# Alternating wide and narrow matmuls in the feed-forward blocks, and moving 40 projection columns into a block of their own

## What was changed

The wide blocks go from runs (seven 512-column matmuls for each block of 128 channels, then eight of 256 columns for each, then the last 512-column one of each) to one block of channels at a time, in which each 512-column matmul is followed by the 256-column one of the same weight tile row. They now wait for the low weights at their start. In the odd stage the 40 columns of `fl` and `kr` become an F chunk of their own, padded to 128 columns; ScalarE copies the result, TensorE turns it back with two transposes, and VectorE reads it there. The `ckv` stage has 256 columns in one chunk. The list of steps of the odd stage is written anew.

```diff
@@ -63,8 +63,8 @@
     t("even_out", "even_w_out_2", 0, 0, 1024, 12, 2)
     ffn(2, "ffn_w_gate_2", "ffn_w_up_2", 0, 0, "ffn_w_down_2", 0)
     t("cq", "odd_w_in_2", 0, 1544, 512, 8, 4)
-    for k in (0, 4):
-        plan.append(("ckv", "T", "odd_w_in_2", 0, [(2056, 288), (1536, 8)], 296, 4, k))
+    plan.append(("odd", "F", "odd_w_in_2", 0, [(1536, 8), (2312, 32)], 128, 8, 0))
+    t("ckv", "odd_w_in_2", 0, 2056, 256, 8, 8)
     f("odd", "odd_w_in_2", 0, 0)
     f("odd", "odd_w_in_2", 0, 512)
     t("vf", "odd_w_in_2", 0, 1024, 512, 8, 4)
@@ -176,16 +176,16 @@
 t7.0 +h +l t7.1 +h +h e8 +l e9 +l +l e10 e11 end
 """
 ODD = """
-@cq fills head
-@ckv t0.0 t0.1 t1.0 t1.1 t2.0 t2.1 lrms0 t3.0 t3.1 t4.0 t4.1 +h t5.0 +l +h +l t5.1 t6.0 t6.1 forget t7.0 t7.1 latent0
-lrms1 +l +h fcrows f0.0 fsoft latent1 f0.1 f1.0 f1.1 fcum +l
-@vf t0.0 kcopy0 t0.1 qcopy0 latent2 t1.0 t1.1 +h t2.0 s16 s17 t2.1 t3.0 t3.1 n16 s18 s19 krope t4.0 n17 u16 t4.1
-vfcopy t5.0 t5.1 t6.0 t6.1 +l u17 n18 +h t7.0 +l t7.1 n19 f2.0 u18 f2.1 +h +h p17 +l qcopy1 u19 f3.0 f3.1
-@uq kcopy1 t0.0 t1.0 s20 +l p19 +h s21 s22 n20 n21 n22 t2.0 t3.0 queries0 t0.1 u20 t1.1 t2.1 +h t3.1 queries1 u21 +h
-@ukv s23 t0.0 +l u22 t1.0 p21 across0.0 kvs0 t0.1 across0.1 +l t1.1
-@odd_out kvs1 n23 across0.2 t0.0 u23 t0.1 across0.3 t1.0 across1.0 t1.1 +h +l across1.1 s24 s25 across1.3 t2.0
-across1.2 +l n24 s26 n25 p23 n26 u24 +h t2.1 u25 s27 rows7 n27 t3.0 p25 u26 s28 s29 n28 u27 s30 s31 e4 n29 n30 n31 p27
-u28 +l t3.1 u29 g4 u30 p29 u31 g5 e5 p31 +h e6 e7 g6 end
+@cq fills head f0.0
+@ckv t0.0 t0.1 t1.0 forget t1.1 fkcopy lrms0 fsoft t2.0 t2.1 t3.0 +l +l t3.1 t4.0 t4.1 +h t5.0 t5.1 +h latent0 t6.0
+t6.1 t7.0 latent1 t7.1 lrms1 f1.0 qcopy0 f1.1 fcum fcrows +l f2.0 +h latent2 f2.1 kcopy0
+@vf +l t0.0 t0.1 t1.0 s16 t1.1 t2.0 n16 t2.1 s17 t3.0 t3.1 t4.0 krope +h s18 t4.1 t5.0 n17 n18 t5.1 u16 s19 u17 t6.0
+t6.1 +l +h t7.0 t7.1 n19 vfcopy f3.0 p17 +l u18 f3.1 +l u19 +h qcopy1 kcopy1 f4.0 f4.1 p19 s20 +h n20 s21
+@uq t0.0 n21 +h t1.0 t2.0 s22 t3.0 +l u20 t0.1 queries0 t1.1 +h n22 queries1 t2.1 t3.1 u21 +h
+@ukv t0.0 s23 u22 kvs0 t1.0 +l n23 p21 across0.0 t0.1 across0.1 t1.1 kvs1
+@odd_out +l across0.2 t0.0 u23 t0.1 +l across0.3 +h t1.0 across1.0 t1.1 across1.1 s24 s25 t2.0 across1.3 across1.2 +l
+n24 s26 n25 n26 u24 p23 t2.1 u25 +h s27 t3.0 n27 p25 u26 s28 u27 n28 e4 s29 s30 p27 u28 rows7 n29 t3.1 g4 e5 n30 u29
+s31 g5 n31 p29 u30 u31 g6 +l p31 e6 e7 +h end
 """
 
 
@@ -485,7 +485,7 @@
     CKh, CKl = area.take([128, 2, S], F32R), area.take([128, 2, S], F32R)
     early = area_at(area.at)
     km = area.take([128, 2, 768])
-    fc, fc2 = early.take([8, S]), early.take([8, S])
+    fk, fc, fc2 = early.take([40, S]), early.take([8, S]), early.take([8, S])
     vm, vf = area.take([128, 2, 512]), area.take([128, 2, 512])
     qh, kh = area.take([66, 8, S]), area.take([66, 8, S])
     odd_mem = (area.take([128, 4, 384]), area.take([128, 4, 384]), area.take([128, 4, 8]))
@@ -541,7 +541,7 @@
     s_yt = sem("s_y_lo")
     s_lsq, s_lst, s_lpow = sem("s_latent_squared"), sem("s_latent_stats"), sem("s_latent_rsqrt")
     s_lrms, s_latm, s_lath = sem("s_latent_normed"), sem("s_latent_turned"), sem("s_latent_hi")
-    s_lat, s_fin = sem("s_latent_lo"), sem("s_forget_in")
+    s_lat, s_fk, s_fgm, s_fin = sem("s_latent_lo"), sem("s_forget_copied"), sem("s_forget_turned"), sem("s_forget_in")
     s_lf, s_fcm, s_fc = sem("s_forget_logs"), sem("s_forget_sums"), sem("s_forget_scaled")
     s_fill, s_fcq, s_fck = sem("s_odd_filled"), sem("s_q_rows_loaded"), sem("s_k_rows_loaded")
     s_qa, s_qr, s_ka, s_kva = sem("s_q_copied"), sem("s_q_roped"), sem("s_k_copied"), sem("s_mla_v_copied")
@@ -612,7 +612,7 @@
         if stage == "even":
             return (2, 3, 0, 1, 2, 3, 0, 1, 2)[n]
         if stage == "odd":
-            return (3, 2, 3, 2)[n]
+            return (5, 3, 2, 3, 2)[n]
         if n < 2:
             return 2 + n
         return 4 + 2 * (n % 2)
@@ -624,7 +624,7 @@
             return (acc_free(4, 1, 0), acc_free(4, 1, 1), (s_zs, 1), (s_zs, 2), (s_dtc, 1), (s_xcv, 1), (s_xcv, 2),
                     (s_xcv, 3), (s_xcv, 4))[n]
         if stage == "odd":
-            return ((s_lrms, 2), (s_lrms, 1), (s_qc, 1), (s_kc, 1))[n]
+            return ((s_xl, xl_at(6, 0, 1)), (s_lrms, 2), (s_lrms, 1), (s_qc, 1), (s_kc, 1))[n]
         q = int(stage[3])
         return (s_xl, xl_at(NORM_BEFORE[q], n - 2, 1)) if n < 4 else wide_at(q, n - 2)
 
@@ -662,7 +662,7 @@
     def t_cols(stage):
         if stage == "uq":
             return [(0, 384), (384, 768)]
-        return [(0, 296 if stage == "ckv" else 512)] if stage in T_BANK or stage == "z1" else [(0, 512), (512, 1024)]
+        return [(0, 256 if stage == "ckv" else 512)] if stage in T_BANK or stage == "z1" else [(0, 512), (512, 1024)]
 
     def t_bank_free(stage, t, j):
         if stage == "sc_out":
@@ -823,26 +823,17 @@
             L = wl[:, i % NLO, 0:8 * width].rearrange("p (k n) -> p k n", k=8)
             o, c = ps[:, bank, blk * S:(blk + 1) * S], slice(blk * 128, (blk + 1) * 128)
             if blk == 0:
-                pe.wait_ge(*((s_hi, split_at(i)) if stage in WIDE else (s_lo, split_at(i))))
+                pe.wait_ge(s_lo, split_at(i))
                 pe.wait_ge(*f_bank_free(stage, n))
             if stage in WIDE:
-                blocks = (blk,) if n == 2 else (0, 1) if blk == 0 else ()
-                cols = lambda m: slice(m * 128, (m + 1) * 128)
-                for m in blocks:
-                    for kt in range(7):
-                        pe.wait_ge(*x_ready(b, kt))
-                        mm(ps[:, bank + m, :], H[:, kt, cols(m)], XT[:, kt, :, :].rearrange("p c s -> p (c s)"),
-                           start=kt == 0, stop=False)
-                pe.wait_ge(s_lo, split_at(i))
-                for m in blocks:
-                    for kt in range(8):
-                        mm(ps[:, bank + m, 0:S], L[:, kt, cols(m)], XTh[:, kt, :], start=False, stop=False)
-                for m in blocks:
-                    ins = mm(ps[:, bank + m, :], H[:, 7, cols(m)], XT[:, 7, :, :].rearrange("p c s -> p (c s)"),
-                             start=False, stop=True)
-                if blocks and blocks[-1] == 1:
-                    ins.then_inc(s_f, 1)
-                return
+                o = ps[:, bank + blk, :]
+                for kt in range(8):
+                    pe.wait_ge(*x_ready(b, kt))
+                    x = XT[:, kt, :, :].rearrange("p c s -> p (c s)")
+                    if kt < 7:
+                        mm(o, H[:, kt, c], x, start=kt == 0, stop=False)
+                    ins = mm(o[:, 0:S], L[:, kt, c], XTh[:, kt, :], start=False, stop=False)
+                ins = mm(o, H[:, 7, c], x, start=False, stop=True)
             for k0 in (0, 4) if stage not in WIDE else ():
                 if k0 == 4:
                     pe.wait_ge(s_lo, split_at(i))
@@ -1068,7 +1059,7 @@
 
         def latent(k):
             bank = (7, 4, 5)[k]
-            pe.wait_ge(*((s_xl, xl_at(6, 1, 1)), (s_xl, xl_at(6, 0, 0)), (s_xl, xl_at(6, 0, 1)))[k])
+            pe.wait_ge(*((s_xl, xl_at(6, 1, 1)), (s_xl, xl_at(6, 0, 0)), (s_fk, 1))[k])
             pe.wait_ge(s_lrms, 2 if k < 2 else 4)
             for i in range(2):
                 for t in range(2):
@@ -1076,9 +1067,16 @@
                                cqkv[k // 2][t][:, tok(2 * (k % 2) + i)], ident)
             ins.then_inc(s_latm, 1)
 
+        def forget():
+            pe.wait_ge(s_fk, 1)
+            pe.wait_ge(s_xl, xl_at(6, 1, 0))
+            for t in range(2):
+                ins = turn(ps[:, 6, t * 40:t * 40 + 40], fk[:, tok(t)], ident[0:40, 0:40])
+            ins.then_inc(s_fgm, 1)
+
         def forget_sums():
             pe.wait_ge(s_lf, 1)
-            pe.wait_ge(s_xl, xl_at(6, 1, 0))
+            pe.wait_ge(s_fin, 1)
             mm(ps[0:8, 6, 0:S], lf[:, 0:8], UO, start=True, stop=False)
             mm(ps[0:8, 6, 128:S], lf[:, 8:16], U, start=False, stop=True).then_inc(s_fcm, 1)
 
@@ -1139,6 +1137,8 @@
                 even_step(*s)
             elif kind == "latent":
                 latent(*k)
+            elif kind == "forget":
+                forget()
             elif kind == "fcum":
                 forget_sums()
             elif kind == "across":
@@ -1316,12 +1316,13 @@
             if name == "lrms":
                 x, n = k[0], (512, 256)[k[0]]
                 act.wait_ge(s_t, t_end(("cq", "ckv")[x]))
-                if x:
-                    act.wait_ge(s_fin, 2)
                 for t in range(2):
                     c = 40 + 2 * x + t
                     activation(cqkv[x][t], ps[:, 2 - 2 * x + t, 0:n], ACT.Square,
                                accum_out=st[:, c:c + 1]).then_inc(s_lsq, 1)
+            elif name == "fkcopy":
+                act.wait_ge(s_f, F_AT["odd", 0])
+                copy(fk[:], ps[0:40, f_bank("odd", 0), 0:S]).then_inc(s_fk, 1)
             elif name == "latent":
```

(12 more changed lines are left out.)

## The program it belongs to

```python
def odd_mixer(x, w_in, fgate_b, q_norm_w, w_uq, kv_norm_w, w_ukv, w_out):
    b, s, _ = x.shape
    proj = x @ w_in
    cuts = np.cumsum([FOX_WIDTH, FOX_WIDTH, FOX_WIDTH, FOX_HEADS, MLA_Q_RANK, MLA_KV_RANK]).tolist()
    qf, kf, vf, fl, cq, ckv, kr = jnp.split(proj, cuts, axis=-1)
    ...
    log_f = jax.nn.log_sigmoid(fl.astype(F32) + fgate_b)
    fcum = jnp.cumsum(log_f, axis=1).transpose(0, 2, 1)
    o_fox = block_causal_attention(heads(qf, FOX_HEADS), heads(kf, FOX_HEADS), heads(vf, FOX_HEADS), fcum)
    ...
    q = heads(rms_norm(cq, q_norm_w) @ w_uq, MLA_HEADS)
    ...
    kv = heads(rms_norm(ckv, kv_norm_w) @ w_ukv, MLA_HEADS)
    k_rope = jnp.broadcast_to(rope_2(kr[:, None], pos), (b, MLA_HEADS, s, MLA_ROPE))
    ...
    return jnp.concatenate([o_fox, o_mla], axis=-1) @ w_out

def swiglu(x, w_gate, w_up, w_down):
    return (jax.nn.silu(x @ w_gate) * (x @ w_up)) @ w_down
```

## The kernel as it stood

| | before |
|---|---|
| median of 3 runs | 1220.01 us (1219.97 to 1220.04) |
| profiled execution, its time / its span | 1219.97 us / 1218.7 us |
| TensorE matmul busy | 1206.2 us (99%) |
| VectorE busy | 877.3 us (72%) |
| ScalarE busy | 644.3 us (53%) |
| GpSimd busy | 63.2 us (5%) |
| granted TensorE clock | 0.998 of full speed |
| share of TensorE in the chain that ended last | 93% |

### Profiler output for the unedited kernel

The page is one execution under the profiler, slowest core; times in us unless marked ns, Lnnn a source line. Parts: engine busy times, 40 slices in busy tenths (PEclk is TensorE's granted clock), DMA queues, the critical chain, the costliest instruction groups (busy, mean ns, idle before and its releaser), DMA issues.

```text
span 1218.7 us, 17014 instructions
## 1 busy us (share of the span) xinstructions
PE 1206.2 (99%) x6885; PEld 1043.4 (86%) x6885; DVE 877.3 (72%) x1205; ACT 644.3 (53%) x818; POOL 63.2 (5%) x84
## 2 busy tenths in 40 slices
PE   9999999999999999999999999999999999999997
PEld 8998888888777888888899888888888987888886
DVE  7757889847776798884677787777467567877744
ACT  6446666634556666653575535444327674644430
POOL 0000000000000000000007410000001001000000
PEclk9999999999999999999999999999999999999999
DMA  9654455554533455565543357555526442755530
GB/s 360 236 203 172 172 195 184 191 216 165 194 135 111 187 183 184 187 219 178 183 170 106 138 177 258 187 188 194 190 90 242 137 159 77 270 185 195 182 130 35
DMA packets 32367, 218.31 MB, mean 179 GB/s; under 512 B 3728, under 2 KB 4000, under 8 KB 7456
## 3 DMA queue, kind: packets, MB, share of 16 engines
q1 hardware_dynamic: 30560, 210.92, 48.8%
q0 software_dynamic: 1728, 6.29, 1.6%
HBM read 216.13 MB, written 1.05 MB: 178 GB/s over the span
## 4 chain that ended last, share of the span: by engine, by line
PE 93%; DVE 3%; ACT 1%; DMA 1%; POOL 1%; issue 0%; SPq 0%; DVEq 0%; POOLq 0%; ACTq 0%
PE ps L916 41%; PE ps L834 21%; PE ps L839 13%; PE ps L841 3%; PE ps L851 3%; PE ps L855 3%; PE ps L852 3%; PE ps L959 1%; PE ps L932 1%; DVE t L1465 1%; PE ps L986 1%; PE ps L969 1%; DMA t<-in_wts 1%; PE ps L1038 0%; PE ps L891 0%; PE ps L1052 0%
## 5 line engine op out<-in xcount | busy, mean ns | idle before, releaser
L916 PE MATMUL ps<-t,t 128*128 128x512 f32 (+2 forms) x2280 | 539.5, 391 | 0.0
L1465 DVE TENSOR_TENSOR t<-t,t 128x2048 fp32r<-128x2048 f32 (+2 forms) x199 | 450.6, 2276 | 107.2 <-PE ps L916 91.0
L1159 ACT CAST t<-t 128x2048 fp32r<-128x2048 f32 (+2 forms) x199 | 375.2, 1895 | 218.2 <-PE ps L916 110.4
L916 PEld LDWEIGHTS ps<-t,t 128*128 128x128 f32 x2280 | 417.7, 188 | 82.6 <-issue 1.4
L834 PE MATMUL ps<-t,t 128*128 128x512 f32 x1120 | 268.9, 390 | 0.0
L834 PEld LDWEIGHTS ps<-t,t 128*128 128x128 f32 x1120 | 210.0, 188 | 45.0
L839 PEld LDWEIGHTS ps<-t,t 128*128 128x128 f32 x1280 | 164.6, 191 | 6.6
L839 PE MATMUL ps<-t,t 128*128 128x256 f32 x1280 | 166.7, 283 | 0.0
L851 PE MATMUL ps<-t,t 128*128 128x256 f32 x360 | 91.1, 285 | 0.0
L852 PE MATMUL ps<-t,t 128*128 128x256 f32 x360 | 90.2, 283 | 0.0
L1530 DVE SCALAR_TENSOR_TENSOR t<-t,t,t 128x254 f32<-128x254 f32 (+1 forms) x176 | 73.2, 477 | 10.8 <-ACT t L1176 10.8
(11 more groups left out here) (207 smaller groups left out, 865.5 us busy)
## 6 DMA issues: line engine op xcount, KB each, us to landing
t<-in_wts SPq DMA_DIRECT2D x194, 1024.0 KB, 4.9
t<-in_rows POOLq DMA_DIRECT2D x12, 512.0 KB, 4.5
t<-in_wts SPq DMA_DIRECT2D x3, 512.0 KB, 6.1
t<-in_wts SPq DMA_DIRECT2D x2, 768.0 KB, 4.5
t<-in_wts SPq DMA_DIRECT2D x2, 592.0 KB, 3.8
t<-in_x_in SPq DMA_DIRECT2D x2, 512.0 KB, 4.2
out<-t SPq DMA_DIRECT2D x4, 256.0 KB, 2.0
t<-in_cst SPq DMA_DIRECT2D x1, 448.0 KB, 13.0
```

The costliest lines, as they stand in the source:

```text
L916: ins = mm(ps[:, t_bank(stage, t, j), 0:c1 - c0], a, w[:, k, c0:c1], start=kt == 0 and part == 0, stop=kt == KTS[stage] - 1 and part == 2)
L1159: copy(wh[:, k, 0:w], wraw[:, r, 0:w]).then_inc(s_hi, 1)
L1465: tt(wl[:, k, 0:w], wraw[:, r, 0:w], wh[:, h, 0:w].bitcast(F32), ALU.subtract).then_inc(s_lo, 1)
```

## Expected

The prediction took TensorE to bound the kernel where the change acts. With alternation at 0, it summed 2.9 + 0.2 - 0.8 - 1.2 + 1.0 = +2.1 us to 1222.0 us, range 1217.5 to 1227.5.

## On the chip

Change in run time: +0.80%.

| | before | after |
|---|---|---|
| median | 1220.01 us | 1229.80 us (1229.60 to 1229.84, 4 runs) |
| after / before | | 1.0080 (95% interval 1.0062 to 1.0097) |
| profiled execution, its time / its span | 1219.97 / 1218.7 us | 1229.85 / 1228.6 us |
| granted TensorE clock | 0.998 | 0.999 |
| matmuls | 6885 | 6911 |

What follows compares the result with a forecast made beforehand.

Steps and rivals of the forecast that it cites:

- Alternation costs about nothing, since a matmul costs its columns plus a constant, whichever neighbour it has: Wide feed-forward blocks: alternating 512 and 256 columns adds 0 us, estimated within -1 to +5 us over 80 chunks.
- the price of all its switches: Wide stretch before the change: a chunk of 5.56 us is 5.54 us of matmuls plus 0.02 us for switching lengths.
- The new block adds 2.9 us on the path and its two transposes 0.2 us, narrower columns give 0.8 us back and a wait of 1.2 us goes: Odd projections: 24 new matmuls +2.9 us, transposes +0.2, 48 matmuls narrowed from 296 columns -0.8, normalised latent's wait -1.2.
- TensorE waits about 1 us for ScalarE's copy of the new block and for the latents: Odd stage: the copy stands behind a cast awaiting weights until about 921.2 us; new TensorE waits, estimated +1.0 us.

## Review

### Why the prediction was wrong

The main cause of the 9.8 us is the mixture of lengths in the feed-forward blocks: about 5.7 us. With the alternation alone the kernel took 1225.81 us against 1220.15 us. The odd stage's new list of steps costs about 3.0 us (1223.97 us with the new odd stage alone, 1220.93 us with the same block of columns in the old list), and the new block of columns itself about 1 us.

- **"Alternation costs about nothing, since a matmul costs its columns plus a constant, whichever neighbour it has": wrong, and the step that failed most.** In the kernel before, long runs of 512 columns settle at 226 to 227 ns from start to start and those of 256 columns at 120 ns; alternating, the two gaps are 235.6 and 117.2 ns on average, 4.6 ns more for a pair than the old order had. That is 1.40 us in each of four stretches of the feed-forward layers, and 0.04 us more in the first block of each. With the same order but 512 columns everywhere, the mean gaps went back to 226.4 to 227.2 ns, so neither the two weight tiles nor the smaller blocks make the cost. With lengths changing half as often, 1.11 of 1.40 us stayed.
- **The hint was in the trace of the kernel before.** After the short matmuls of a chunk, the next wide ones start 234, 236, 228, 232 and 231 ns apart, and only then 227. Means over fourteen, rounded to 0.227 us, hide this. The prediction did see 0.02 us for each chunk beyond the settled rates, and called it the price of all its switches; but that chunk changes length once in each direction, and the change makes it do so some 14 times. Asked "what if each change costs that", the rows would have said up to 80 x 13 x 0.02 = 21 us; the 5.7 us measured lie between that and nothing.
- **A rule of the Trainium skill gives the same wrong answer.** The Trainium skill, "TensorE: Matmul & The Clock Gate", in the section "Wait — 56ns, not 53.3ns?", puts the start-to-start distance of back-to-back matmuls at the full clock at the columns divided by 2.4 GHz plus about 2.5 ns. By it the order would not matter. Here, with a weight load for each matmul, the settled gaps are 226.7 ns for 512 columns and 119.5 to 120 ns for 256, about 13 ns over the columns' time, and 235.7 ns for a wide one followed by a narrow one. The measurement decides.
- **"The new block adds 2.9 us on the path and its two transposes 0.2 us, narrower columns give 0.8 us back and a wait of 1.2 us goes", +1.1 us: near, with the transposes too small.** With the block put into the old list of steps, the odd stage grew by 1.02 us. The 24 matmuls took 2.87 us, and they fill TensorE's wait in front of its first transposes of the normalised latent, which is gone. The 48 narrower matmuls start 0.120 us apart where those of 296 columns started 0.135 us apart, so the saving is 0.7 us, close to the forecast. The two transposes took 0.44 us of TensorE's time. These terms make 2.87 + 0.44 - 0.7 - 1.2 = 1.4 us; a second wait, of 0.2 us for the forget gate's logarithms, went as well, and the last 0.2 us are not assigned. So the closeness of 1.1 to 1.02 us is in part luck.
- **"TensorE waits about 1 us for ScalarE's copy of the new block and for the latents": the cause was right, the size too large.** ScalarE's cast waits for its weights and the copy follows it, at 925.37 us; TensorE's recorded wait is 0.22 us. With 21 of the block's 24 matmuls left out, TensorE waited 2.65 us for the same copy and went on only 0.1 us sooner (at 921.33 instead of 921.44 us), so this copy does set the pace there.
- **The new list of steps was not priced at all behind the projections.** From the first matmul of the next projection (vf, the values) to the next feed-forward blocks TensorE needs 103.70 us with the new list and 101.56 us with the old one, though one group of 0.35 us moved out of that part: 2.5 us more. Recorded are 1.8 us of it: two waits of 0.6 us in the attention and one of 0.5 us for the layer norm, and 0.1 us more in a wait that was there before. The remaining 0.7 us is not assigned to single instructions. The other 0.5 us of the list's 3.0 us lies in front of that projection. The forecast read only the rows in front.

That mixing lengths costs time is shown; what in the engine makes a wide matmul slower for some places behind a narrow one is not, and stays open. The weight loads are an untested candidate: their records last 187 to 192 ns in either order, longer than the 120 ns from a narrow matmul to the next start, and the run with 512 columns everywhere gave each load more time as well.

### What to carry to other kernels

On an engine that is busy 99% of the time, 4.6 ns in each of 1280 pairs is 0.5% of the kernel: price an order change by differences of starts in ns, for each kind of neighbour, not by means over runs. Keep matmuls of one length together in long runs where the order is free. And when a hand-set order of steps is rewritten, count the waits over the whole stage: work that is added in front of a wait can be nearly free (1 us for 2.9 us of matmuls), while a new order can cost three times that, most of it far behind the added work (2.5 of 3.0 us).

### What the runs showed of the hardware

- A 512-column matmul starts its successor after 226 to 227 ns in a run of its kind, after 228 to 236 ns for five places behind a run of 256-column ones, and after 235.7 ns on average where the two lengths alternate. The short one gains a little from a long one before it: 113 ns for the first and 120 ns later in a run. Behind four 128-column transposes, too, the 512-column starts, from the second on, lie 229 to 236 ns apart before they settle (the run from 911.50 us in the trace before).
- After 3 us in which TensorE was busy for 0.67 us, its granted clock read 0.50 for the next 3 us, 1.2 instead of 2.4 GHz, and 256-column matmuls there started 213 to 214 ns apart instead of 120 ns. The Trainium skill, "TensorE: Matmul & The Clock Gate", in the section "What's actually happening", names these two levels; the trace agrees.
- Two transposes of 40 columns set between 256-column matmuls held TensorE for 0.44 us: the start behind the first 256-column matmul after them came 0.22 us later, where it is 0.12 us inside a run.
